# Quarter sums of the gate and up weights made by GpSimd during the attention, three sets per head and in place

## The edit

The 22 sets of the gate and up weights leave the input projection and are made in the attention: three behind the first three of the five query copies of each head from the second on, and the one that is left at the end. The 11 sets of the down weights stay in the input projection, in the order 3, 2, 2, 2, 2 over its blocks. Every set is made in place, in a buffer of four quarters instead of eight, with one load instead of two; the next set's load is issued after the second operation, once the store from two sets ago has landed. The order of the four sums in HBM differs, and the tables `SUM` of the two feed-forward phases follow it.

```diff
 def in_proj_phase(...):
-    OPS = 7
+    SETS = (3, 2, 2, 2, 2)
-        ops = sb("ops", [P, 2, 8, TB])
+        ops = sb("ops", [P, 2, 4, TB])
...
             def token_block(tb, more, conv):
-                for n in range(OPS * tb, min(OPS * (tb + 1), 3 * FP)):
-                    if n + 1 < 3 * FP:
-                        load_ops(n + 1)
-                    make_ops(n)
+                for n in range(sum(SETS[:tb]), sum(SETS[:tb + 1])):
+                    make_set(n)
...
 def attention_phase(...):
+    SETS = 2 * FP
+        ops = sb("ops", [P, 2, 4, TB])
...
+            def load_set(n):
+                wait(pool, ops_stored[n % 2], 16 * (n // 2))
+                pool.dma_start(ops[:, n % 2].rearrange("p q c -> p (q c)"), w_up[n]).then_inc(ops_loaded[n % 2], 16)
+
+            def make_set(n):
+                buf = n % 2
+                pool.wait_ge(ops_loaded[buf], 16 * (n // 2 + 1))
+                a21, a11, a12, a22 = (ops[:, buf, q] for q in range(4))
+                pool.tensor_tensor(a22, a21, a22, ALU.add).then_inc(ops_made, 1)
+                pool.wait_ge(ops_made, 4 * n + 1)
+                pool.tensor_tensor(a21, a11, a21, ALU.subtract).then_inc(ops_made, 1)
+                if n + 1 < SETS:
+                    load_set(n + 1)
+                pool.wait_ge(ops_made, 4 * n + 2)
+                pool.tensor_tensor(a11, a22, a11, ALU.subtract).then_inc(ops_made, 1)
+                pool.wait_ge(ops_made, 4 * n + 3)
+                pool.tensor_tensor(a12, a12, a11, ALU.subtract).then_inc(ops_made, 1)
+                pool.wait_ge(ops_made, 4 * n + 4)
+                pool.dma_start(w_up_ops[n], ops[:, buf]).then_inc(ops_stored[buf], 16)
+
+            def head_sets(n, head):
+                for g in range(BANDS):
+                    twin_q_high(head, g)
+                    if g < 3:
+                        make_set(n + g)
...
             for g in range(BANDS):
                 twin_q_high((0, 0), g)
-            pairs(pool, pair)
+            load_set(0)
+            for h in range(1, HEADS):
+                head_sets(3 * (h - 1), (h // 2, h % 2))
+            for n in range(3 * (HEADS - 1), SETS):
+                make_set(n)
```

More of the change, by code:

```diff
@@ L67, in split_products, with in_proj_phase @@
     return pe.matmul(out, w_lo, x_hi, start=False, stop=last, skip_group_check=resumed)
-def in_proj_phase(nc, x, w_in, cols, qk_w, bias_pad, copies, ident_dram, w_ffn, w_down, q_s, k_s, v_s, z_s, dtT, xbcT, xcT,
-                  w_ops, wd_ops):
+def in_proj_phase(nc, x, w_in, cols, qk_w, bias_pad, copies, ident_dram, w_down, q_s, k_s, v_s, z_s, dtT, xbcT, xcT, wd_ops):
     SLOTS = 12
@@ L571, in h_low @@
                     .then_inc(h_lo_done, 1)
[L573 to L586, removed]
@@ L588, in load_ops @@
-            def load_ops(n):
+            w_halves = w_down.rearrange("(h k p) c -> k p h c", h=2, p=P)
+            def load_set(n):
                 if n >= 2:
                     pool.wait_ge(ops_stored[n % 2], 16 * (n // 2))
[L592 to L597, removed]
-                buf = n % 2
[L600 to L617, removed]
@@ new lines, in load_set @@
+                pool.dma_start(ops[:, n % 2].rearrange("p (h l) c -> p h (l c)", h=2), w_halves[n]) \
+                    .then_inc(ops_loaded[n % 2], 16)
+            def make_set(n):
+                buf = n % 2
+                b11, b12, b21, b22 = (ops[:, buf, q] for q in range(4))
+                pool.wait_ge(ops_loaded[buf], 16 * (n // 2 + 1))
+                pool.tensor_tensor(b11, b12, b11, ALU.subtract).then_inc(ops_made, 1)
+                pool.wait_ge(ops_made, 4 * n + 1)
+                pool.tensor_tensor(b12, b22, b12, ALU.subtract).then_inc(ops_made, 1)
+                if n + 1 < FP:
+                    load_set(n + 1)
+                pool.wait_ge(ops_made, 4 * n + 2)
+                pool.tensor_tensor(b22, b22, b11, ALU.subtract).then_inc(ops_made, 1)
+                pool.wait_ge(ops_made, 4 * n + 3)
+                pool.tensor_tensor(b21, b21, b22, ALU.subtract).then_inc(ops_made, 1)
@@ L618, in make_ops @@
                 pool.wait_ge(ops_made, 4 * n + 4)
-                dst = w_ops[n // 2, n % 2] if n < 2 * FP else wd_ops[n - 2 * FP]
-                pool.dma_start(dst, ops[:, buf, 4:8]).then_inc(ops_stored[buf], 16)
+                pool.dma_start(wd_ops[n], ops[:, buf]).then_inc(ops_stored[buf], 16)
             def token_block(tb, more, conv):
-                for n in range(OPS * tb, min(OPS * (tb + 1), 3 * FP)):
-                    if n + 1 < 3 * FP:
-                        load_ops(n + 1)
-                    make_ops(n)
+                for n in range(sum(SETS[:tb]), sum(SETS[:tb + 1])):
+                    make_set(n)
@@ L645, in _ @@
             pool.wait_ge(consts_made, 2)
-            load_ops(0)
+            load_set(0)
             for tb in range(NTB):
@@ L649, in _ @@
             pool.wait_ge(bias_copied, 16 * 16)
-            pool.wait_ge(ops_stored[0], 16 * 17)
-            pool.wait_ge(ops_stored[1], 16 * 16)
+            pool.wait_ge(ops_stored[0], 16 * (FP // 2 + 1))
+            pool.wait_ge(ops_stored[1], 16 * (FP // 2))
         @block.tensor
@@ L730, in __init__, with attention_phase @@
         self.dt_loaded = sem("dt_loaded")
-def attention_phase(nc, q_s, k_s, v_s, copies, masks, ident_dram, mixT, scan, scan_sources):
+def attention_phase(nc, q_s, k_s, v_s, copies, masks, ident_dram, mixT, scan, scan_sources, w_ffn, w_ops):
     NT = 20
@@ L824, in attention_phase @@
         o_stored = some("o_stored", BANDS)
+        ops_loaded = some("ops_loaded", 2)
+        ops_made = sem("ops_made")
+        ops_stored = some("ops_stored", 2)
         def wait(eng, s, n):
@@ L931, in twin_q_high, with load_set, make_set @@
                 pool.tensor_tensor(qb[head[1]][0:HEAD, cols], high, one[0:HEAD].broadcast_to([HEAD, TB]), ALU.mult).then_inc(qb_out, 1)
[L933 to L937, removed]
+            w_up = w_ffn.rearrange("i m p q k c -> (i m) p (q k c)")
+            w_up_ops = w_ops.rearrange("i m p q c -> (i m) p q c")
+            def load_set(n):
+                wait(pool, ops_stored[n % 2], 16 * (n // 2))
+                pool.dma_start(ops[:, n % 2].rearrange("p q c -> p (q c)"), w_up[n]).then_inc(ops_loaded[n % 2], 16)
+            def make_set(n):
+                buf = n % 2
+                pool.wait_ge(ops_loaded[buf], 16 * (n // 2 + 1))
+                a21, a11, a12, a22 = (ops[:, buf, q] for q in range(4))
+                pool.tensor_tensor(a22, a21, a22, ALU.add).then_inc(ops_made, 1)
+                pool.wait_ge(ops_made, 4 * n + 1)
+                pool.tensor_tensor(a21, a11, a21, ALU.subtract).then_inc(ops_made, 1)
+                if n + 1 < SETS:
+                    load_set(n + 1)
+                pool.wait_ge(ops_made, 4 * n + 2)
+                pool.tensor_tensor(a11, a22, a11, ALU.subtract).then_inc(ops_made, 1)
+                pool.wait_ge(ops_made, 4 * n + 3)
+                pool.tensor_tensor(a12, a12, a11, ALU.subtract).then_inc(ops_made, 1)
[6 more added lines that the diff above has]
+                        make_set(n + g)
             for i in range(2):
@@ L946, in _ @@
                 twin_q_high((0, 0), g)
-            pairs(pool, pair)
+            load_set(0)
+            for h in range(1, HEADS):
+                head_sets(3 * (h - 1), (h // 2, h % 2))
+            for n in range(3 * (HEADS - 1), SETS):
+                make_set(n)
             for b in range(BANDS):
                 pool.wait_ge(o_stored[b], 16 * HEADS // 2)
+            for buf in range(2):
+                pool.wait_ge(ops_stored[buf], 16 * FP)
         @block.vector
@@ L2175, in ffn_up_phase @@
     QUARTER = {0: 1, 4: 2, 5: 3}
-    SUM = {1: 1, 2: 2, 3: 0, 6: 3}
+    SUM = {1: 1, 2: 0, 3: 3, 6: 2}
     C11, C12, C21, C22 = range(4)
@@ L2511, in ffn_down_phase @@
     WHOLE = {0: (0, 0), 2: (1, 0), 6: (1, 1)}
-    SUM = {1: 1, 3: 2, 4: 0, 5: 3}
+    SUM = {1: 3, 3: 1, 4: 0, 5: 2}
     BANKS = (0, 1, 0, 1, 0, 1, 0)
@@ L2726, in build @@
     wd_ops = scratch("wd_ops", (FP, P, 4, TB))
-    in_proj_phase(nc, x, w_in, cols, qk_rows, rpb, copies, ident, w_ffn, w_down, q_s, k_s, v_s, z_s, dtT, xbcT, xcT,
-                  w_ops, wd_ops)
+    in_proj_phase(nc, x, w_in, cols, qk_rows, rpb, copies, ident, w_down, q_s, k_s, v_s, z_s, dtT, xbcT, xcT, wd_ops)
     with ExitStack() as ctx:
@@ L2732, in build @@
         attention_phase(nc, q_s, k_s, v_s, copies, masks, ident, mixT, scan,
-                        (dtT, (ident, ident_bf, tri, tri_masks, head_rows, ssm_gain)))
+                        (dtT, (ident, ident_bf, tri, tri_masks, head_rows, ssm_gain)), w_ffn, w_ops)
         ssd_phase(nc, xcT, z_s, pick, mixT, scan)
```

## The computation

```python
def hybrid_layer(x, ...):
    h = rmsnorm(x, norm1_w)
    proj = h @ w_in
    q, k, v, z, xBC, dt_f, dt_b = jnp.split(proj, splits, axis=-1)
    ...
    att = neighbourhood_attention(q, k, v, rpb)     # 8 heads of 64, 8 x 16 window on a grid
    ...
    ssm = ssd_mixer(z, xBC, ...)
    x = x + jnp.concatenate([att, ssm], axis=-1) @ w_out
    h2 = rmsnorm(x, norm2_w)
    return x + (jax.nn.silu(h2 @ w_gate) * (h2 @ w_up)) @ w_down
```

## Baseline

| | |
|---|---|
| time, median of 3 runs | 3319.32 us (3314.33 to 3326.24) |
| the profiled execution | 3326.84 us, its span 3324.7 us |
| TensorE matmul busy | 3098.3 us, 93% of the span |
| VectorE, ScalarE, GpSimd busy | 58%, 42%, 18% |
| granted TensorE clock, mean | 0.965 |
| HBM | 461.93 MB read, 177.75 MB written |

### Profiler output for the unedited kernel

How to read it: one execution, slowest core, us unless ns; L and a number is a source line. 1 busy time by engine, 2 the same in 40 slices (tenths; PEclk the granted TensorE clock), 3 DMA queues, 4 the chain that set the end, 5 groups by cost and what they waited for, 6 DMA issues and landing times. The chain is left out here.

```text
span 3324.7 us, 47134 instructions
## 1 busy us (share of the span) xinstructions
PE 3098.3 (93%) x15816; PEld 2657.1 (80%) x15816; DVE 1927.8 (58%) x2831; ACT 1385.6 (42%) x2631; POOL 611.5 (18%) x587
## 2 busy tenths in 40 slices
PE   7999999995999788879969999999999998999999
PEld 6877877774889656658858888899999997888887
DVE  3346456463667547954455555766676664455655
ACT  3334334343778446832233322433343333334443
POOL 5353535321111056822210000000000000000000
PEclk9999999997999898989989999999999999999999
DMA  8675959577666132356764444655575555666875
GB/s 276 233 280 217 336 192 334 186 262 152 136 143 125 40 91 73 88 184 206 222 219 149 144 152 142 220 174 173 176 242 167 176 173 208 237 214 229 282 249 209
DMA packets 499889, 640.87 MB, mean 193 GB/s; under 512 B 174512, under 2 KB 299872, under 8 KB 495328
## 3 DMA queue, kind: packets, MB, share of 16 engines
q1 hardware_dynamic: 473280, 533.21, 51.1%
q0 software_dynamic: 23600, 100.80, 8.5%
q10 hardware_dynamic: 2880, 5.24, 0.4%
HBM read 461.93 MB, written 177.75 MB: 192 GB/s over the span
## 5 line engine op out<-in xcount | busy, mean ns | idle before, releaser
L65 PE MATMUL u_acc<-u_h_hi,u_w_hi 128*128 128x384 f32 (+1 forms) x1848 | 653.0, 353 | 23.9 <-DVE u_h_lo L2382 19.9
L66 PE MATMUL u_acc<-u_h_lo,u_w_hi 128*128 128x384 f32 (+1 forms) x1848 | 652.6, 353 | 0.0
L67 PE MATMUL u_acc<-u_h_hi,u_w_lo 128*128 128x384 f32 (+1 forms) x1848 | 652.6, 353 | 0.0
L65 PEld LDWEIGHTS u_acc<-u_h_hi,u_w_hi 128*128 128x128 f32 x1848 | 347.8, 188 | 49.6 <-DVE u_w_lo L2370 24.7
L66 PEld LDWEIGHTS u_acc<-u_h_lo,u_w_hi 128*128 128x128 f32 x1848 | 347.7, 188 | 24.4
L67 PEld LDWEIGHTS u_acc<-u_h_hi,u_w_lo 128*128 128x128 f32 x1848 | 347.7, 188 | 24.2
L2626 ACT CAST d_hi<-d_raw 128x896 fp32r<-128x896 f32 (+1 forms) x231 | 224.3, 980 | 282.0 <-DMA d_raw<-hid_ops 150.7
L460 DVE TENSOR_TENSOR i_w_lo<-i_raw,i_w_hi 128x2048 fp32r<-128x2048 f32 x60 | 151.1, 2518 | 303.0 <-ACT i_w_hi L332 303.0
L65 PE MATMUL d_acc<-d_hi 128*128 128x512 f32 x770 | 300.7, 391 | 16.9 <-DVE d_lo L2647 12.7
L2647 DVE TENSOR_TENSOR d_lo<-d_raw,d_hi 128x896 fp32r<-128x896 f32 (+1 forms) x231 | 252.0, 1132 | 109.1 <-ACT d_hi L2626 103.6
L66 PE MATMUL d_acc<-d_lo,d_hi 128*128 128x512 f32 x770 | 300.3, 390 | 0.0
(11 more groups left out here) (262 smaller groups left out, 5815.4 us busy)
## 6 DMA issues: line engine op xcount, KB each, us to landing
u_w_lo<-w_ops SPq DMA_DIRECT2D x264, 256.0 KB, 3.0
i_raw<-w_in_dram SPq DMA_DIRECT2D x60, 1024.0 KB, 6.9
u_w_raw<-w_ffn_dram SPq DMA_DIRECT2D x198, 256.0 KB, 3.1
d_raw<-wd_ops SPq DMA_DIRECT2D x132, 256.0 KB, 5.6
d_raw<-hid_ops SPq DMA_DIRECT2D x154, 192.0 KB, 6.1
d_raw<-w_down_dram SPq DMA_DIRECT2D x99, 256.0 KB, 5.7
i_ops<-w_ffn_dram POOLq DMA_DIRECT2D x44, 512.0 KB, 6.2
w_ops<-i_ops POOLq DMA_DIRECT2D x22, 1024.0 KB, 6.0
```

Of the source, the lines that this page charges most:

```text
L65: pe.matmul(out, w_hi, x_hi, start=first, stop=False, skip_group_check=resumed)
L66: pe.matmul(out, w_hi, x_lo, start=False, stop=False, skip_group_check=resumed)
L67: return pe.matmul(out, w_lo, x_hi, start=False, stop=last, skip_group_check=resumed)
```

## Expected

TensorE was taken to bound both phases, with DMA the tight part in the attention; 14 us gained and 6 us lost took 3319 to 3311 us, 8 times in 10 between 3292 and 3336 us.

## On the chip

New time over old: 1.0168, so slower.

The changed kernel takes 3375.54 us (median, 3375.21 to 3379.43), the kernel before 3320.7 us beside it. The ratio is 1.0168, 95% interval 1.0148 to 1.0189: 1.7% slower. The span of the profiled execution went from 3324.7 to 3373.1 us.

The account below looks back on a forecast made before the run.

Parts of the forecast that it names:

- 14 us gained in the input projection: Input projection: three long TensorE waits for VectorE's copy shrink, some 8 us, and slow matmuls behind them give about 6 us.
- 6 us lost in the attention: Attention: DMA need of about 42 us per 36 us head, first excess absorbed, no sets in last head; 6 us lost.
- not by 8: Input projection: TensorE's three long waits for VectorE's copy shrink to about the last block's size, some 8 us gained.
- the 6 of the forecast: Input projection: slow matmuls after TensorE's waits, 0.63 us instead of 0.39 us each, give about 6 us.
- that step of the prediction: Attention: VectorE reads mostly PSUM there, so little slowing from GpSimd was expected.
- GpSimd, whose 5.16 us of work per head leave room for some 17 us more: Attention: GpSimd's 5.16 us of work per head was said to leave room for some 17 us more.
- the first excess is absorbed ... I count 6 us lost in all: Attention: loads issued a head ahead absorb the first DMA excess, and the last head has no sets; 6 us lost.
- The sum before it: Attention DMA: 25 us per head plus 17.6 us for three sets, about 42 us per 36 us head.
- The prediction's own way to a slowdown: Attention: saturated DMA stretches five heads about 6 us each, TensorE's clock drops; 30 us lost, 3335 us; slower overall 0.28.
- the prediction's own excess: Attention: about 42 us of DMA work per 36 us head; about 6 us stretch per head if DMA is saturated.

## Looking back

### Why the prediction was wrong

The forecast was 3311 us, from 14 us gained in the input projection and 6 us lost in the attention. The kernel took 3375.54 us: the 14 us were gained, and 56 us were lost in the attention. The main cause is the order of work on GpSimd: TensorE waited 41.8 us, at seven head changes, for query copies that stood behind three sets. With the five copies of a head put ahead of its sets, 28 of the 56 us came back; full DMA engines made most of the rest.

**The gain was right in its mechanism, and in size as a sum.** It was to come from VectorE's convolution steps, slowed by GpSimd's additions (9.52 us for eight, 5.44 us without additions), and from TensorE's wait and low clock behind them. After the change eight steps take 5.38 us, and the attention's first score came 13.9 us earlier. The terms were less exact than their sum: TensorE's wait fell from 12.6 to 0.5 us, by 12.1 and not by 8; its busy time on the projection's products fell by 5.6 us (697.14 to 691.55), near the 6 of the forecast; and of the 16.5 us by which the last of these products came earlier, 2.6 were lost again before the first score. That 14 met 13.9 is in part luck. Without any sums of the gate and up weights the kernel took 0.9945 of the time before. The longest single step fell from 4612 to 753 ns; these steps read two operands from SBUF. The Trainium skill's page "GPSIMD Engine Reference" (section 8, Key points) says that GpSimd contends with VectorE instructions that have two SBUF inputs; the trace agrees. In the attention VectorE mostly reads PSUM, and its busy time was 196.14 us before and 196.68 us after, so that step of the prediction held too.

**The step that failed first: "GpSimd, whose 5.16 us of work per head leave room for some 17 us more".** It compared busy time with a head's length. GpSimd works in order, the changed kernel puts three sets ahead of the fourth and fifth query copies, and the next head's scores need all five. What counts is how long the sets last between the first copy and the last, waits included. In one head the first copy starts 8.3 us after TensorE's first scores, the last two start 33.3 us later and take 2.0 us: 43.6 us, in a head that took 36. TensorE then waited 41.8 us for the copies at seven head changes, and ran at a granted clock of 0.89 instead of 0.97 in that stage (16.65 us more busy). This order was not in the prediction at all, not even among the ways to be slower.

**The step that failed second: "the first excess is absorbed ... I count 6 us lost in all".** The sum before it was sound: 25 us of DMA for a head's own loads and 17.6 us for three sets, 42 us in 36. With all five copies put ahead of the sets the DMA share was 0.99 to 1.07 in stretches of 42 us, and TensorE waited for queries and keys instead of copies. The attention took 315.5 us, against 289.4 us without the sets: 26 us for full engines, not 6. The prediction took a head's lead of the loads for a lasting cushion, but an excess of 6 us per head uses it up once and comes again with each head. Halving the loads of queries and keys in that kernel brought the attention to 291.1 us. The prediction's own way to a slowdown, 30 us for saturated DMA, had the size of this second cause about right; it did not have the first.

**The two causes, apart.** The kernel loads the queries and keys of each head twice, for their high and low parts. From the first to the last score the attention takes:

| | sets behind the copies | three sets between the copies |
|---|---|---|
| queries and keys loaded twice (mean DMA share 0.91 and 0.81) | 315.5 us | 343.5 us (the change) |
| queries and keys loaded once (0.85 and 0.74) | 291.1 us | 325.6 us |

Without sets it is 289.4 us. The order alone costs 34.5 us, full DMA alone 24.4 us; together they cost 52.4 us, a little less than their sum, probably since a head that waits for copies gives DMA time. The order is the larger of the two, and the one that bound: the changed kernel's TensorE waits for copies and never for keys. But it hides most of the other. With additions of one column, still between the copies and with full transfers, TensorE waited 2.2 us for copies and 25.8 us for keys, and the attention took 330.7 us, 41.3 us more than without sets. That is near the prediction's own excess paid in each of the seven heads that have sets (7 times 6 us). With the copies first the same transfers cost 26.1 us; there the sets run on into the last head (DMA share 0.63 in its 35 us, 0.29 with the short additions), which may be why, but no run tested it. With two sets per head neither cause binds: 288.1 us between the copies, 294.1 us behind them, and no wait of TensorE for copies or, over 1.1 us, for keys.

**Why the copies came too late.** In the kernel before, the last copy of a head begins 24 to 26 us after the first, since each waits for ScalarE's part of the queries. Three sets had to fit into about that time. With them the last two begin 29 to 34 us after the first. In one head the three sets last 30 us, about 20 us of GpSimd's own work and 10 us of waits for loads and stores, and taking away either part is nearly enough: with additions of one column it is 25 to 28 us and TensorE waits 2.2 us for the copies, with an eighth of the bytes 25 to 30 us and 7.8 us. With the loads of queries and keys halved it is still 29 to 31 us, so full DMA engines are not the main reason that a set lasts so long; and with half sets in four half buffers GpSimd waited for no transfer, but its own work per set grew from 6.7 to 9.8 us, and TensorE's wait stayed at 43.4 us.

**What stays open.** Of the loss, 4.6 us lie between the last score and the scan. In this stretch TensorE waits 8.3 us at the phase change instead of 4.5 us; with one set per head the whole stretch was 35.6 us, with two 36.7 us, with three 38.5 us, but with three made as half sets 35.6 us. The reason stays open.

**Is there a better version?** With all sets left in the input projection but made in place in two buffers, the kernel took 0.9955 (0.9928 to 0.9982) of the time before; that is the only full version here whose interval lies below 1 clearly. One or two sets per head with the copies first reached 0.9977 and 0.9982, with intervals that touch 1. Four buffers in the input projection brought 0.9997: the sets' additions no longer met VectorE's copy, but convolution loads came late (43.3 us of waits on ScalarE instead of 14.6), most likely because its sets came in a denser burst.

### What to carry to other kernels

Background work on an engine that also has a small duty on the critical path is measured by elapsed time, with its waits for loads and stores, between that duty's first and last piece; put the duty first, or so little work between that it fits. Before moving transfers into a phase, add their DMA time to the phase's own for each period of its loop: if the sum exceeds the period, prefetching hides it once, not in each turn. Where two limits lie close together, the trace names only the one that binds: here taking away either alone gave back about half of the loss at most, and the waits changed their name. Moving work out of a phase can pay just as expected (13.9 us here) and lose four times that where it lands, so both ends need a sum.

### What the runs showed of the hardware

- Large and small pieces cost DMA very differently. In the attention after the change, 45.09 MB of the sets' queue (7.3 KB per packet) took 34.7% of all engines' 349 us, which is 372 GB/s of the time they took; 29.35 MB of the loads' queue (244 bytes per packet, mostly pieces of 256 bytes) took 41.5%, or 203 GB/s. The Trainium skill's page "DMA: Bandwidth & Descriptors" (Specifications) wants at least 512 bytes per transfer for full rate; these rows agree, though the two queues differ in more than the size of their pieces.
- The DMA time of two queues adds. The attention before had a share of 0.58 over 287.3 us, 167 us, and the sets' queue took 121 us: 288 us. With the copies ahead of the sets the share was 0.91 over 315.5 us, 287 us.
- GpSimd's addition of half the columns takes over half the time: 1.27 us for 128x512, 0.73 to 0.79 us for 128x256.
- Single executions of one kernel spread more than some of these changes move it (3307 to 3343 us in 31 runs of the kernel before). In two profiled executions most of the difference lies in the scan and goes with its clock: with one set per head the 299 us from 1144 to 1443 ran at a granted clock of 0.87, and with two sets between the copies the same work took 279 us at 0.93, though neither edit touches the scan; the two executions differ by 24.5 us in all.

```profile
core 0: us, PE busy (x) PEld busy (x) DVE busy (x) ACT busy (x) POOL busy (x), PEclk, DMA share, GB/s
1144.00:1443.00 299.00, 243.33 (x1401) 175.09 (x1402) 196.88 (x284) 178.81 (x626) 170.53 (x159) 0.87 0.30 88
```

```profile
1138.00:1417.00 279.00, 222.62 (x1401) 160.69 (x1399) 209.82 (x283) 179.13 (x625) 178.96 (x159) 0.93 0.32 95
```
